# One staging ring of four slots for values and merge gates, and the first head's weights in parts

### Which function is being tuned?

```python
h = rmsnorm(x, norm_g)                       # x: 16 x 2048 x 1024 (prompt), 8 x 64 x 1024 (sample)
q, k, v, ga, u, gb, mg = split_proj(h, w_in) # all columns from one 1024 x 8192 projection
z = einsum('bqhd,bkhd->bhqk', q, k) * 128 ** -0.5   # 8 heads of 128, strictly causal
log_1m = where(mask, log_sigmoid(z) - z, 0)
a = where(mask, exp(log_sigmoid(z) + cumsum_from_the_right(log_1m) - log_1m), 0)
att = einsum('bhqk,bkhd->bqhd', a, v)        # samples also attend to 4096 cached keys and values
pb = multi_scale_pool(u, ...) * pool_scale   # trailing means over 2, 4, 8, 16 frames, then 256 x 256 maps
y_a = (att * silu(ga)) @ w_br_a
y_b = (pb * silu(gb)) @ w_br_b
m = sigmoid(mg[:, :1024]) * y_a + sigmoid(mg[:, 1024:]) * y_b
y = rmsnorm(x + m @ w_out, final_g)          # outputs: y, k, v and the pooling buffer
```

### What was edited?

Values and merge gates are staged in one ring of four tiles instead of two rings of two. Each tile has a semaphore for value stores and one for gate stores; an eviction waits for the store of the tile's prior tenant, of whichever kind. The first head's weights are no longer issued in full before everything else; their eight parts go out two at a time behind the first value groups. The kernel's text also gains two switches, AHEAD and TRANSPOSES, that stand at the values which keep the plan as it was (logits one piece ahead, one transpose for each tile); the transpose of tiles by PE, which was not in use, is dropped.

```diff
+VSLOTS = 4
+AHEAD = 1
+TRANSPOSES = "tile"
...
-    vst = [ra.alloc("vst%d" % i, [128, 512], F32) for i in range(2)]
+    vst = [ra.alloc("vst%d" % i, [128, 512], F32) for i in range(VSLOTS)]
...
-    mst = [ra.alloc("mst%d" % i, [128, 512], F32) for i in range(2)]
...
+    def staged():
+
+        return [now("vs%d" % i) for i in range(VSLOTS)]
+
+    last_staged = [None] * VSLOTS
+
+    def stage(kind):
+
+        n = tick("stage") - 1
+        st = Rec(kind, slot=n % VSLOTS, prior=last_staged[n % VSLOTS], no=tick("%s%d" % (kind, n % VSLOTS)))
+        last_staged[n % VSLOTS] = st
+        return st
...
     def v_item(s, half, tt, ntok):
         g = group("act")
-        v = tick("v") - 1
+        v = stage("vs")
...
     def m_item(s, j, side, t0, n):
-        m = tick("ms") - 1
+        m = stage("ms")
...
     for i in range(2):
         issue_unit(i, 0)
-        pump(KC)
+        if i == 0 or VSLOTS == 2:
+            pump(KC)
...
+        def slot_stored(e, st):
+
+            if st.prior is not None:
+                e.wait_ge((s_vs if st.prior.kind == "vs" else s_ms)[st.slot], 16 * st.prior.no)
...
                 elif kind == "evict vproj":
                     e.wait_ge(s_pg, st.g.f + 1)
-                    if st.v > 1:
-                        e.wait_ge(s_vs[st.v % 2], 16 * (st.v // 2))
-                    e.activation(out=vst[st.v % 2][0:st.ntok, :], in_=st.g.bank[0:st.ntok, :], func=AF.Identity).then_inc(s_ea, 1)
+                    slot_stored(e, st.v)
+                    e.activation(out=vst[st.v.slot][0:st.ntok, :], in_=st.g.bank[0:st.ntok, :], func=AF.Identity).then_inc(s_ea, 1)
...
                 elif kind == "evict m":
                     e.wait_ge(s_pg, st.g.f + 1)
-                    if st.m > 1:
-                        e.wait_ge(s_ms[st.m % 2], 16 * (st.m // 2))
-                    e.activation(out=mst[st.m % 2][:, 0:st.n], in_=st.g.bank[:, 0:st.n], func=AF.Sigmoid).then_inc(s_ea, 1)
+                    slot_stored(e, st.m)
+                    e.activation(out=vst[st.m.slot][:, 0:st.n], in_=st.g.bank[:, 0:st.n], func=AF.Sigmoid).then_inc(s_ea, 1)
```

More of the change, by code:

```diff
@@ L109, in build_nc @@
     vtokc = [ra.alloc("vtokc%d" % i, [128, 2, 1024], BF16) for i in range(3)]
-    mst = [ra.alloc("mst%d" % i, [128, 512], F32) for i in range(2)]
-    om = [ra.alloc("om%d" % i, [128, 1024], F32) for i in range(2)]
-    ASR = 8192
+    om = [ra.alloc("om%d" % i, [128, 1024], F32) for i in range(AHEAD + 1)]
+    ASR = 8192 if AHEAD == 1 else 7168
     AS = ra.alloc("AS", [128, ASR], BF16)
@@ L349, in v_load @@
         v_loads[(s, h)] = Rec("values", s=s, h=h, no=tick("vl%d" % (h % 2)), left=0)
-        push(v_loads[(s, h)], "vload", 4, need=need, vs=halves("v"))
+        push(v_loads[(s, h)], "vload", 4, need=need, vs=staged())
     head_ready = {}
@@ L495, in tile_out @@
             if TRANSPOSE == "dma":
-                add("T", t=t)
+                add("T", t=t, ps=t.ps)
             else:
@@ L503, in tile_out, with plan_av @@
                 t.tp = now("ev_act")
-        def plan_av(t):
+        def plan_av(t, part):
             ch = t.chunk
-            final = t is ch.tiles[-1]
+            final = t is ch.tiles[-1] and part != "upper"
             for q in t.ps:
@@ L512, in plan_av @@
                 ensure(v_loads[(s, ch.h)])
-            add("AV", ch=ch, t=t, final=final)
+            add("AV", ch=ch, t=t, final=final, part=part)
             if ch.sample and not final:
@@ L537, in plan_attention @@
         pump(4)
-        add("Z", p=flat[0], zfree=[tenant[b] for b in (3, 4) if b in tenant])
-        add("S", p=flat[0])
+        for nx in flat[:AHEAD]:
+            add("Z", p=nx, zfree=[tenant[b] for b in (3, 4) if b in tenant and nx is flat[0]])
+            add("S", p=nx)
         for j, p in enumerate(flat):
@@ L566, in plan_attention @@
             pump(1 + len(loader) // 12)
-            if j + 1 < len(flat):
-                nx = flat[j + 1]
+            if j + AHEAD < len(flat):
+                nx = flat[j + AHEAD]
                 if nx.cache is not None:
@@ L590, in plan_attention @@
                 plan_mult(m)
+                if TRANSPOSES == "piece":
+                    add("T", t=m.t, ps=[m])
+                    if not m.final and m.t.sample is None and m.t is m.t.chunk.tiles[-1]:
+                        due.append((clock + LAG, lambda t=m.t: plan_av(t, "upper")))
                 if m.final:
-                    if TRANSPOSE == "dma":
+                    if TRANSPOSES == "piece":
+                        pass
+                    elif TRANSPOSE == "dma":
                         tile_out(m.t)
@@ L596, in plan_attention @@
                     if m.t is m.t.chunk.tiles[-1] or m.t.chunk.sample:
-                        due.append((clock + LAG, lambda t=m.t: plan_av(t)))
+                        part = "lower" if TRANSPOSES == "piece" and m.t.sample is None and not m.first else "all"
+                        due.append((clock + LAG, lambda t=m.t, part=part: plan_av(t, part)))
             flush_rest()
@@ L604, in plan_attention @@
             plan_mult(m)
-            due.append((clock, lambda: tile_out(m.t)))
-            due.append((clock + LAG, lambda: plan_av(m.t)))
+            if TRANSPOSES == "piece":
+                add("T", t=m.t, ps=[m])
+            else:
+                due.append((clock, lambda: tile_out(m.t)))
+            due.append((clock + LAG, lambda: plan_av(m.t, "lower" if TRANSPOSES == "piece" else "all")))
         while due or fill["items"]:
@@ L691, in plan_seq @@
             tenant[b] = Rec("logits", ev=now("piece"))
-        add("bstart", ms=halves("ms"), ksc=now("ksc"), kss=halves("ksc"), ks=halves("kc"), kc=now("kc"), vs=halves("v"), av=now("av"))
+        add("bstart", ms=[now("ms%d" % i) for i in range(VSLOTS)], ksc=now("ksc"), kss=halves("ksc"), ks=halves("kc"), kc=now("kc"), vs=staged(), av=now("av"))
         pend = None
@@ L720, in plan_seq @@
         for m in merges[:4]:
-            add("gload", m=m, av=now("av"), ms=halves("ms"))
+            add("gload", m=m, av=now("av"), ms=[now("ms%d" % i) for i in range(VSLOTS)])
         o_at = {}
@@ L736, in side_b @@
             if k + 4 < len(merges):
-                add("gload", m=merges[k + 4], av=now("av"), ms=halves("ms"))
+                add("gload", m=merges[k + 4], av=now("av"), ms=[now("ms%d" % i) for i in range(VSLOTS)])
         for m in merges[:3]:
@@ L826, in build_nc @@
         s_ed = sem("s_ed")
-        s_vs = [sem("s_vs%d" % i) for i in range(2)]
+        s_vs = [sem("s_vs%d" % i) for i in range(VSLOTS)]
         s_vl = [sem("s_vl%d" % i) for i in range(2)]
@@ L835, in build_nc @@
         s_sgm = sem("s_sgm")
-        s_ms = [sem("s_ms%d" % i) for i in range(2)]
+        s_ms = [sem("s_ms%d" % i) for i in range(VSLOTS)]
         s_z = sem("s_z")
@@ L896, in attention_over, with transposed @@
             e.wait_ge(s_av, st.av)
+        def transposed(e, t, part):
+            if TRANSPOSES == "tile":
+                e.wait_ge(s_tr[t.t % 8], 16 * (t.t // 8 + 1))
+            else:
+                for p in t.ps:
+                    if part == "all" or (p.c0 > 0) == (part == "upper"):
+                        e.wait_ge(s_tr[p.p % 8], 16 * (p.p // 8 + 1))
         def tensor(e):
@@ L971, in tensor @@
                     ins.then_inc(s_z, 1)
[L972 to L979, removed]
                 elif st.kind == "AV":
@@ L983, in tensor @@
                     for q in ([t] if ch.sample else ch.tiles):
[L984 to L988, removed]
+                        transposed(e, q, st.part)
+                    if ch.cg and st.part != "lower" and (not ch.sample or t.sample == 0):
                         e.wait_ge(s_gate, ch.cg)
@@ L991, in tensor @@
                         e.wait_ge(s_vl[ch.h % 2], 64 * v_loads[(ch.s, ch.h)].no)
-                        for kb in range(4 * ch.c + 4):
+                        k0, k1 = 8 if st.part == "upper" else 0, 8 if st.part == "lower" else 4 * ch.c + 4
+                        for kb in range(k0, k1):
                             q0 = max(kb - 4 * ch.c, 0) * 128
-                            ins = e.matmul(psO[:, q0:512], lhsT=vtok[ch.h % 2][:, kb, :], rhs=at[:, kb, q0:512], start=kb == 0, stop=True,
-                                           skip_group_check=kb > 0)
+                            first = kb == k0 and st.part != "lower"
+                            ins = e.matmul(psO[:, q0:512], lhsT=vtok[ch.h % 2][:, kb, :], rhs=at[:, kb, q0:512], start=first, stop=True,
+                                           skip_group_check=not first)
                     else:
@@ L1113, in scalar @@
                     e.wait_ge(s_ea, m.g.ev)
-                    e.dma_start(out=gates[m.s, m.j, m.side, :, m.t0:m.t0 + m.n], in_=mst[m.m % 2][:, 0:m.n]).then_inc(s_ms[m.m % 2], 16)
+                    e.dma_start(out=gates[m.s, m.j, m.side, :, m.t0:m.t0 + m.n], in_=vst[m.m.slot][:, 0:m.n]).then_inc(s_ms[m.m.slot], 16)
```

(33 more changed lines are left out.)

### What did one profiled run look like?

The page is one execution under the profiler, slowest core; times in us unless marked ns, Lnnn a source line. Parts: engine busy times, 40 slices in busy tenths (PEclk is TensorE's granted clock), DMA queues, the critical chain, the costliest instruction groups (busy, mean ns, idle before and its releaser), DMA issues.

```text
span 2088.1 us, 33792 instructions; the slowest of 8 cores (2061.3 to 2088.1 us)
## 1 busy us (share of the span) xinstructions
PE 1680.1 (80%) x8524; PEld 764.8 (37%) x8524; DVE 1394.5 (67%) x1591; ACT 940.1 (45%) x1613; POOL 657.3 (31%) x993
## 2 busy tenths in 40 slices
PE   5877677778888899687978888887777667999796
PEld 3433333333333344343433333343333233444342
DVE  4477776878888686465424897887867766673434
ACT  4466564666666222232135676665656551220202
POOL 3533241311220563312524322123313106635040
PEclk9988898989998999899999999999989889999998
DMA  8799797998887722775847878889979785227564
GB/s 227 144 165 167 124 144 156 143 155 147 157 139 168 174 38 32 188 243 180 183 155 127 151 133 157 156 152 174 158 132 162 144 153 111 31 32 184 181 172 151
DMA packets 461925, 307.51 MB, mean 147 GB/s; under 512 B 329776, under 2 KB 401456, under 8 KB 461744
## 3 DMA queue, kind: packets, MB, share of 16 engines
q1 hardware_dynamic: 373632, 214.35, 44.5%
q0 software_dynamic: 88112, 91.00, 29.7%
HBM read 218.17 MB, written 85.38 MB: 145 GB/s over the span
## 4 chain that ended last, share of the span: by engine, by line
PE 42%; DMA 20%; issue 11%; DVE 11%; ACT 7%; POOL 4%; SPq 3%; DVEq 0%; ACTq 0%; POOLq 0%
DMA AT<-AS 10%; PE psG L929 8%; PE psO L994 6%; PE psG L1048 5%; PE psG L1020 4%; DVE PS L1219 4%; PE psG L937 4%; PE z L1048 3%; PE z L1020 3%; PE psG L920 3%; PE z L953 3%; DMA v_p<-vst 3%; ACT AS L1133 2%; DMA gates<-mst 2%; SPq L1490 2%
## 5 line engine op out<-in xcount | busy, mean ns | idle before, releaser
L1126 ACT ACTIVATE om<-z 128x1024 f32<-128x1024 f32 (+7 forms) x404 | 319.3, 790 | 345.6 <-PE z L953 145.1
L1219 DVE TENSOR_TENSOR_SCAN PS<-om 128x128 bf16<-128x128 f32 (+7 forms) x260 | 350.9, 1350 | 136.3 <-ACT om L1126 123.2
L929 PE MATMUL psG<-hT,W 128*128 128x512 bf16 (+1 forms) x1728 | 383.0, 369 | 41.4 <-DMA W<-w_h 13.0
L1219 DVE TENSOR_TENSOR_SCAN PS<-om,PS 128x1024 bf16<-128x1024 f32 x136 | 319.1, 2346 | 31.5 <-ACT om L1126 31.0
L1133 ACT ACTIVATE AS<-z 128x1024 bf16<-128x1024 f32 (+7 forms) x404 | 320.2, 793 | 4.8 <-DMA AT<-AS 4.8
L937 PE MATMUL psG<-hT,W 128*128 128x512 bf16 (+1 forms) x1152 | 264.8, 376 | 13.8 <-ACT mst L1103 9.9
L953 PE MATMUL z<-kT,qT 128*128 128x512 bf16 (+3 forms) x640 | 184.9, 362 | 96.7 <-ACT AS L1133 90.3
L929 PEld LDWEIGHTS psG<-hT,W 128*128 128x128 bf16 x1728 | 155.7, 100 | 221.5 <-issue 71.6
L1232 DVE TENSOR_TENSOR AS<-AS,PS 128x1024 bf16<-128x1024 bf16 (+7 forms) x404 | 222.4, 551 | 0.4
L1370 POOL CAST kT<-kst 128x512 bf16<-128x512 f32 x64 | 72.0, 1126 | 423.4 <-ACT kst L1095 423.4
L994 PE MATMUL psO<-AT,vtok 128*128 128x512 bf16 (+3 forms) x640 | 143.2, 375 | 65.8 <-DMA AT<-AS 64.3
(11 more groups left out here) (122 smaller groups left out, 2209.7 us busy)
## 6 DMA issues: line engine op xcount, KB each, us to landing
gates<-mst SPq DMA_DIRECT2D x128, 256.0 KB, 2.9
gt<-gates SPq DMA_DIRECT2D x64, 512.0 KB, 5.3
v_p<-vst POOLq DMA_DIRECT2D x64, 256.0 KB, 3.8
k_p<-kst SPq DMA_DIRECT2D x64, 256.0 KB, 4.5
o<-xp SPq DMA_DIRECT2D x32, 512.0 KB, 4.2
y_p<-o SPq DMA_DIRECT2D x32, 512.0 KB, 2.9
xt<-xp SPq DMA_DIRECT2D x28, 512.0 KB, 6.9
W<-w_h POOLq DMA_DIRECT2D x128, 96.0 KB, 5.1
```

Source lines behind the costliest of these rows:

```text
L929: ins = e.matmul(st.g.bank[:, 0:st.n], lhsT=Wh[st.u.slot][:, kc, j, :], rhs=hT[:, kc, st.t0:st.t0 + st.n], start=kc == 0, stop=kc == KC - 1)
L1126: e.activation(out=om[p.p % 2][:, 0:L], in_=zb[p.p % 2][:, 0:L], func=AF.Sigmoid, scale=-SCALE).then_inc(s_om, 1)
L1219: e.tensor_tensor_scan(out=P_[:, p.c1:p.c0:-1], data0=src_, data1=src_, initial=init, op0=ALU.mult, op1=ALU.bypass).then_inc(s_sc, 1)
```

### How long did it take before?

| | |
|---|---|
| time, median of 3 runs | 2076.93 us (2074.56 to 2088.7) |
| the profiled execution's own time | 2089.6 us |
| its span, slowest core | 2088.1 us (the eight cores 2061.3 to 2088.1) |
| PE busy | 1680.1 us, 80% of the span |
| VectorE (DVE) busy | 1394.5 us, 67% |
| ScalarE (ACT) busy | 940.1 us, 45% |
| GpSimd (POOL) busy | 657.3 us, 31% |
| queue q1 (transposes, loads and stores of SyncE) | 214.35 MB, 44.5% of 16 engines' span |
| queue q0 (loads and stores of GpSimd) | 91.00 MB, 29.7% |
| granted TensorE clock, mean by core | 0.926 to 0.933 |

### What happened to the run time?

The kernel now needs 0.61% more time.

The kernel after takes 1.0061 times the time of the kernel before (95% interval 1.0033 to 1.0089): 0.6% slower, where 1.4% faster was forecast. On 2081.8 us, the median before, that is some 13 us. The medians of all runs (2081.84 and 2107.27 us, 12 runs each) lie further apart because several runs after were disturbed ones; the ratio leaves those out. The profiled executions of the two kernels took 2089.6 and 2091.1 us.

A forecast was written before the change was run, and what follows sets the result against it. ScalarE's waits for two-slot stores were taken to reach the end in part, with PE, DVE and transposes hanging on it. Gains of 0, 11 and 18 us gave 2077 - 29 = 2048 us, 8 in 10 between 2018 and 2074.

The forecast's parts named there:

- The first head's weights in parts: At the start: weights leave the first value weights' queue, but last parts issue just before the first query group; counted 0.
- The value stores at the start: ScalarE's waits there: 27.5 us of 41 us in the chain can go; DMA's limited rate leaves 11 us counted.
- The stores in the attention stages: In both stages, 42 us of gate-store and 20 us of value-store waits can go; a third counted, 18 us.
- The other side: Slower case, 2100 us: denser stores, transposes (209 us of chain) a tenth longer, late weights 5 us; over 1% slower: 0.05.
- the next limit: In the attention stages: transposes, 10% of the chain, stand ready to bound; a freed engine often only meets them sooner.

### Why was the prediction wrong?

The kernel after is 0.6% slower (1.0033 to 1.0089), and the prediction had 1.4% faster, 2048 us, the sum of three counts: nothing for weights that come later, 11 us for value stores at the start, 18 us for stores during attention. The main cause of the loss is the count that it set to zero: PE (TensorE) stood about 10 us at the start, waiting for the first head's weights. The gain that was to outweigh it did not come either, since ScalarE's shorter waits for stores came back as longer waits of PE for transposes.

**The first head's weights in parts: counted 0, measured 0.7%.** The prediction saw that the last parts are "issued only behind evictions, just before the first query group needs them", and set against them that the value weights no longer share the queue. That trade did not come off. With this half of the change alone the kernel took 1.0072 (1.0029 to 1.0114) times its time before, that is 15 us more, and the value phase ended 10.4 us later, at 92.0 instead of 81.6 us. The value weights landed no sooner: the first value group started at 24.2 us on the median core before, at 23.9 us with this half alone and at 25.8 us with the whole change. And the last two parts of the first head's weights, issued from 36.8 us on in the slowest core, landed by 47.9 us, while row tiles of x were being loaded (DMA share 0.88). PE stood for them 9.5 to 11.5 us, on each of the eight cores. PE had ended its fourth value group at 36.7 us and was ready for the first head's query group, so their whole time to landing lay open. The price could have been read before: a part of these weights took 5.1 us by the median from issue to landing, over a whole run, and the value weights at the start of the kernel 15.8 us, while the first value groups follow each other on PE every 2.2 us; parts issued behind the eviction of the third group can't land before the fourth is done.

What the wait then touched was more than PE. ScalarE stood 14.2 us at the eviction of the query group, with the normalization of the next row tiles behind it. SyncE stood 13.6 to 16.4 us on the eight cores at the store of the first head's keys, whose eviction comes after that; the next loads of x stand behind this store in its order, and DMA fell to a share of 0.00 for 6 us. On the slowest core:

```profile
SPq L1491 <- ACT kst L1126: 16.4, 1, 16.4
```

The 16 matmuls after the wait took 6.55 us instead of 3.45, at a granted clock of 0.50. By the Trainium skill, page "PSUM — Partial Sum Buffer", section "Engine vs sequencer instructions", matmuls start and complete in program order. The trace agrees: value groups whose weights had long landed waited behind the query group, and PE was busy 0.67 us out of 12.

**The value stores at the start: counted 11 us, worth 2 to 5 us.** The chain of waits put 27.5 us on them. With the ring of four alone the value phase ended at 79.2 us instead of 81.6; in two later pairs of kernels, one with the ring and one without it in each, it ended at 78.0 instead of 83.4 and at 78.3 instead of 81.7. The prediction held that sum against what DMA can move and not against PE, which was next in line. From 20 to 80 us before, PE was busy 52.1 to 54.4 us of 60 on the eight cores, so no cure of another engine's waits could have won more than 8 us there. With the ring, the chain of that stretch is PE's groups back to back.

**The stores in the attention stages: counted as a third of the chain's share, 18 us, worth nothing that shows.** (A third of the 42 and 20 us that it named is 21 us, and with that the sum is 2045 us; either is far from what was measured.) The ring did what it was to do: ScalarE's waits for stores fell from 153 to 16 us by the mean core with the ring alone, and the kernel took 1.0005 (0.9961 to 1.0048) times its time, so at most 8 us can have been won, the start included. The waits had moved on from engine to engine: ScalarE's sigmoids came sooner, PE's waits for them fell by some 46 us (99 to 52), PE came sooner to the products of attention weights and values, which stand at a fixed place in its order, and waited 45 us more there for transposes (84 to 130). The next logits stand behind those products, so ScalarE waited 78 us more for logits (249 to 327). All of PE's waits together were 306 us before and 304 us with the ring. The prediction named the transposes as the next limit, and that was right; it was wrong to let a third through. That this is the cause was shown by easing it: with these products planned later, in the kernel before and in the one with the ring alone, the one with two rings took 0.9773 (0.9737 to 0.9809) and the one with the ring of four 0.9672 (0.9624 to 0.9720), so the ring won 1.0%; with half of the attention weights' blocks transposed, 0.9706 (0.9660 to 0.9752) and 0.9559 (0.9512 to 0.9606), 1.5%. What held the kernel was where the products stand in PE's order, and not DMA's throughput: with the later products and the ring, DMA was busy 0.94 of the attention stages instead of 0.89, and the whole took 3.3% less time for the same transfers.

The Trainium skill, page "Perfetto Trace Analysis", section "Optimization Strategies", advises that where the matmul engine idles for other engines, those engines that block the critical path be optimized. By that rule, read from PE's waits alone, of which 99 us are put down to ScalarE's sigmoids, the ring should have paid. Here the measurement differs as long as the transposes stand next behind, and agrees once they are eased.

**The other side.** The prediction's case for a slower kernel, 2100 us, gave 5 us to the late weights and the rest to transposes that take a tenth longer. Of its reasons one came true: the weights cost two to three times those 5 us. The transposes were no slower: they took 4.5 to 4.6 us by the median from issue to landing on the eight cores, and 4.4 to 4.6 us before.

What stays open: the first attention stage is 6 us longer after than before (578.1 and 571.9 us), and 2.4 us longer with the late weights alone, while the second is the same. With the ring alone it is 8.5 us longer, and 9 us longer by the mean of the four cores whose clock was the same, but the two halves of the chip before differ by 9 us as well, 567 and 576 us. With the later products too the first stage is the one in which the ring wins nothing: PE's waits for transposes rise there from 4 to 32 us. Whether the ring costs something in that stage was not settled.

### What carries over to other kernels?

A wait in the chain is worth at most what lies between it and the next engine in the same stretch: read that engine's busy share there, and where the others stand in their fixed order, before a share of the chain is counted as time. When one engine's waits vanish, look at the sum of all the waits of the engine that bounds the stage; if it hasn't fallen, the waits have moved, and the place they moved to is the thing to change (here, one number that plans the products later gave 2.3%, and only then did the ring give its 1%). And a load that is put off until shortly before its use has to be priced by its time to landing at that very moment, with all that stands behind its user in program order.

### What did the runs show of the hardware?

After a wait of 11.5 us, in which PE did almost nothing, its granted clock stood at 0.50 for the next 6 us, the 1.2 GHz level. It had fallen during the wait: by the mean it was 1.00 from 36 to 40 us, 0.56 from 40 to 44 us and 0.50 from 44 to 54 us. The 16 matmuls of the query group took 6.55 us instead of 3.45. So the wait of 11.5 us cost another 3 us at the slow level, 14.6 us in all on this core. Its value phase ended at 94.2 us, and at 81.7 on the same core before, so some 2 us were caught up behind it.

DMA busy at 0.89 in the attention stages looked like a limit and wasn't: with the later products and the ring the same stages ran at 0.94, with the transposes' median time to landing going from 4.4 to 4.6 us up to 4.6 to 5.0 us by core.
